# Own token groups loaded and normalised after the conditioning blocks, their squares added on VectorE

**Profile.** The page is one execution under the profiler, slowest core; times in us unless marked ns, Lnnn a source line. Parts: engine busy times, 40 slices in busy tenths (PEclk is TensorE's granted clock), DMA queues, the critical chain, the costliest instruction groups (busy, mean ns, idle before and its releaser), DMA issues.

```text
span 2074.4 us, 37439 instructions; the slowest of 8 cores (2063.9 to 2074.4 us)
## 1 busy us (share of the span) xinstructions
PE 1934.6 (93%) x12674; PEld 1164.7 (56%) x12674; DVE 1375.0 (66%) x2267; ACT 846.0 (41%) x1463; POOL 127.0 (6%) x243
## 2 busy tenths in 40 slices
PE   6675979999999999899999999999998999999994
PEld 5552435556485556566666666665555666666653
DVE  2444887997702348797667667669876666666676
ACT  3326877887411122243342342444431432432431
POOL 0001100010001000000000000000000000000000
PEclk9886989999999999999999999999999999999997
DMA  9989585676838988466666666667788666666663
GB/s 231 253 189 166 101 146 95 122 127 114 177 63 147 216 191 189 90 122 114 113 120 117 112 118 121 112 129 157 139 177 184 123 112 115 120 115 113 120 120 124
DMA packets 55049, 286.01 MB, mean 138 GB/s; under 512 B 6352, under 2 KB 13648, under 8 KB 28496
## 3 DMA queue, kind: packets, MB, share of 16 engines
q0 software_dynamic: 34416, 224.15, 62.3%
q1 hardware_dynamic: 20448, 59.48, 8.5%
HBM read 488.85 MB, written 18.89 MB: 245 GB/s over the span
## 4 chain that ended last, share of the span: by engine, by line
PE 81%; DMA 8%; DVE 6%; issue 3%; ACT 2%; DVEq 0%; SPq 0%; ACTq 0%; POOL 0%; POOLq 0%
PE ps L786 49%; PE ps L541 12%; PE ps L775 8%; PE ps L672 4%; DMA w_ff<-w_ff 2%; PE ps L601 2%; DMA xso<-x_own 2%; DMA xso<-x_oth 1%; DMA w_ada<-w_ada 1%; PE ps L858 1%; PE ps L888 1%; DMA w_out<-w_out 1%; PE ps L663 1%; PE ps L559 1%; PE ps L589 1%
## 5 line engine op out<-in xcount | busy, mean ns | idle before, releaser
L1178 ACT ACTIVATE ps<-ps 128x384 f32<-128x384 f32 x366 | 173.9, 475 | 501.7 <-PE ps L786 501.4
L786 PE MATMUL ps<-h2T,w_ff 128*128 128x384 bf16 x1488 | 264.8, 327 | 8.0 <-ACT aT L1161 3.9
L786 PE MATMUL ps<-aT,w_ff 128*128 128x384 bf16 x1408 | 251.0, 327 | 8.0 <-DMA w_ff<-w_ff 8.0
L786 PEld LDWEIGHTS ps<-h2T,w_ff 128*128 128x128 bf16 x1488 | 145.3, 98 | 106.5 <-issue 11.5
L786 PEld LDWEIGHTS ps<-aT,w_ff 128*128 128x128 bf16 x1408 | 137.7, 98 | 100.9 <-issue 10.8
L1697 DVE SCALAR_TENSOR_TENSOR xA<-ps,modT,xA 128x384 f32<-128x384 f32 (+2 forms) x244 | 118.9, 509 | 99.5 <-PE ps L786 52.2
L786 PE MATMUL ps<-h2S,wS 128*128 128x384 bf16 x992 | 182.2, 327 | 0.4 <-DVE h2S L1616 0.4
L786 PE MATMUL ps<-aS,wS 128*128 128x384 bf16 x960 | 175.9, 326 | 0.0
L1161 ACT ACTIVATE aT<-ps 128x384 bf16<-128x384 f32 x256 | 124.4, 489 | 53.8 <-DVE ps L1665 29.5
L1672 DVE TENSOR_TENSOR ps<-ps,rest 128x384 f32<-128x384 f32 x124 | 69.8, 566 | 108.5 <-PE ps L786 72.2
L1839 POOL DMA_DIRECT2D w_ff<-w_ff x128 | 67.6, 528 | 1141.3 <-PE ps L786 1034.3
(11 more groups left out here) (188 smaller groups left out, 3037.2 us busy)
## 6 DMA issues: line engine op xcount, KB each, us to landing
w_ff<-w_ff POOLq DMA_DIRECT2D x128, 1024.0 KB, 8.4
w_ada<-w_ada POOLq DMA_DIRECT2D x48, 1024.0 KB, 13.7
w_out<-w_out POOLq DMA_DIRECT2D x16, 1024.0 KB, 13.2
xso<-x_own SPq DMA_DIRECT2D x6, 2048.0 KB, 19.7
xso<-x_oth SPq DMA_DIRECT2D x4, 2048.0 KB, 24.3
xA<-x_res SPq DMA_DIRECT2D x16, 384.0 KB, 18.8
xB<-x_res SPq DMA_DIRECT2D x16, 384.0 KB, 33.7
x1s<-xB SPq DMA_DIRECT2D x16, 384.0 KB, 3.6
```

The lines of the kernel that those rows point to most:

```text
L786: i = E.matmul(ps(b, HALF), lhsT=aop(x, an)[:, k, :], rhs=bop(x, bn, k), start=first and k == 0, stop=k == 7, skip_group_check=not first)
L1178: i = E.activation(out=ps(b, HALF), in_=ps(bank_of(x, frm), HALF), func=AF.Identity)
```

**Timings so far.**

| what | value |
| --- | --- |
| time, median of 3 runs | 2078.04 us (2077.49 to 2078.41) |
| span of the profiled execution, slowest core (core 3) | 2074.4 us |
| spans of the 8 cores | 2063.9 to 2074.4 us |
| TensorE busy | 1934.6 us (93%) |
| VectorE busy | 1375.0 us (66%) |
| ScalarE busy | 846.0 us (41%) |
| matmuls that sum squares in the opening (320, line 601) | 82.1 us |
| 0 to 191 us: TensorE, VectorE, ScalarE busy; DMA share | 127.35, 74.63, 78.33 us; 0.95 |
| 191 to 304 us: TensorE, VectorE, ScalarE busy; DMA share | 91.41, 96.82, 85.81 us; 0.79 |

**Computes.**

```python
shift1, scale1, gate1, shift2, scale2, gate2 = split(silu(cond) @ w_ada + b_ada, 6)
h = rmsnorm(x, norm1_g) * (1 + scale1) + shift1      # D_MODEL = 2048
proj = h @ w_in                                      # y_rg, x_rg, u, v: 1024 columns each
xc = centred_conv4(x_rg)
hf, hb = forward and backward gated linear scans over tokens(xc)
x = x + gate1 * (concat(gelu(y_rg) * (hf + hb), chunk_mlp(u, v)) @ w_out)
x = x + gate2 * (relu(rmsnorm(x, norm2_g) * (1 + scale2) + shift2 @ w_ff1) ** 2 @ w_ff2)
return rmsnorm(x, final_g), last scan states
```

**Modification.** Only the four groups of the other half are loaded and normalised in the opening, with the first four conditioning blocks between them; the other twelve blocks follow, with three heads' `w_x` multiplied as they come. The six own groups are loaded once block ("ada", 0, 6) has landed, and are squared, summed and normalised one in each of the steps 0 to 5 of the other half. For all ten groups VectorE adds the four quarters of the squares, and TensorE sums over partitions with 4 matmuls. The last third of the own tokens is scaled on VectorE, the first two on ScalarE. `own_tile` of head 0 moves to step 5, that of head 1 to step 6, the late conditioning blocks to steps 3 to 7. Buffers and the layout of `hT` are moved to suit, and the first gate weights of the own heads wait for the last own group and the convolution of step 5.

```diff
-OPEN_MODS = (0, 1, 1, 1, 1, 1, 1, 1, 2, 2)
-LATE_MODS = (1, 2, 1, 1, 1, 1, 1, 0)
+OPEN_MODS = 4
+LATE_MODS = (0, 0, 0, 1, 1, 2, 2, 2)
 V_FIRST = (range(0, 2), (2,), (3,), (4,), (5,))
-GOW_AFTER = (("ada", 2, 5), ("ada", 3, 3), ("ada", 3, 5), ("ada", 3, 7), ("ada", 4, 1), ("y", 6), ("y", 7))
+GOW_AFTER = (("x", 1), ("ada", 3, 3), ("ada", 3, 5), ("ada", 3, 7), ("ada", 4, 1), ("y", 6), ("y", 7))
...
-                for h in range(2):
+                for h in range(3):
                     for t, (a, n_) in enumerate(XT):
                         if c == 0:
+                            if t == 0:
+                                E.wait_ge(wx_in[h], 16)
                             xb[h, t] = open_bank(h * 2 + t, "xo", h, t)
                         i = E.matmul(ps(xb[h, t], n_), lhsT=wx[h][:, c, :], rhs=hTo[:, c, a:a + n_], start=c == 0, stop=c == 15)
                         if c == 15:
                             i.then_inc(bk.full[xb[h, t]], 1)
             xdone[0] = upto
 
-        wx = None
-        seen = []
-        for i_ in range(10):
-            b = open_bank(4 + i_ % 2, "ss", i_)
-            for k in range(4):
-                E.wait_ge(sq_done.h, sq_done.at(i_, k))
-                for c in range(4):
-                    i = E.matmul(ps(b, 256), lhsT=ones_f[:, :], rhs=sqo[k % 2][:, c * 256:(c + 1) * 256],
-                                 start=k + c == 0, stop=k * 4 + c == 15)
-                if k < 3:
-                    i.then_inc(sq_read.h, sq_read.up(i_, k))
-                else:
-                    i.then_inc(bk.full[b], 1)
-            if i_ == 3:
-                wx = [take(("xo", h)) for h in range(2)]
-            for v, k in open_at[i_]:
-                mod_block(v, k)
-                seen.append((v, k))
-            if i_ >= 4:
-                x_progress(known_chunks(seen[:-1]))
-        for v, k in open_rest:
-            mod_block(v, k)
-            x_progress(known_chunks(seen))
-            seen.append((v, k))
+        for i_ in range(4):
+            b = open_bank(6, "ss", i_)
+            E.wait_ge(sq_added.h, sq_added.at(i_, 2))
+            for c in range(4):
+                i = E.matmul(ps(b, 256), lhsT=ones_f[:, :], rhs=sqo[0][:, c * 256:(c + 1) * 256], start=c == 0, stop=c == 3)
+            i.then_inc(bk.full[b], 1)
+            mod_block(*open_mods[i_])
+        for n in range(OPEN_MODS, 16):
+            mod_block(*open_mods[n])
+            x_progress(known_chunks(open_mods[:n]))
         x_progress(16)
-        for h in range(2):
-            b = open_bank(4 + h, "xo", h, 2)
+        for h, b in enumerate((6, 0, 1)):
+            open_bank(b, "xo", h, 2)
             product(b, lambda c: wx[h][:, c, :], lambda c: hTo[:, c, 1024:1026], 2).then_inc(bk.full[b], 1)
-            leave_at_bank(("xo", h), b)
...
+        def own_sums(g):
+            b = open_bank(None, "ss", 4 + g)
+            E.wait_ge(sq_added.h, sq_added.at(4 + g, 2))
+            for c in range(4):
+                i = E.matmul(ps(b, 256), lhsT=ones_f[:, :], rhs=sqo[0][:, c * 256:(c + 1) * 256], start=c == 0, stop=c == 3)
+            i.then_inc(bk.full[b], 1)
...
+        oth_x(3)
         oth_te(0)
-        oth_x(2)
+        oth_x(4)
         oth_te(1)
-        oth_x(3)
+        oth_x(5)
         xw = None
         for h in range(8):
             if h + 2 < 8:
                 oth_te(h + 2)
-            if h + 4 < 8:
-                oth_x(h + 4)
-            if h == 2:
+            if h < 6:
+                own_sums(h)
+            if h + 6 < 8:
+                oth_x(h + 6)
+            if h == 5:
                 xw = take(("x", 0))
-                E.wait_ge(own_scaled.h, own_scaled.at(15))
-            if 2 <= h < 5:
-                b = own_tile("x", 0, h - 2, xw)
-            if h == 4:
+                for t in range(3):
+                    if t < 2:
+                        E.wait_ge(own_scaled.h, own_scaled.at(t, 15))
+                    else:
+                        E.wait_ge(last_scaled.h, last_scaled.at(15))
+                    b = own_tile("x", 0, t, xw)
                 leave_at_bank(("x", 0), b)
-            if h == 5:
-                own_tiles("x", 1)
             if h == 6:
                 own_gates(0, 0)
+                own_tiles("x", 1)
...
+        def squares(i_):
+            E.wait_ge(xso_in[i_], 16)
             for k in range(4):
-                if k >= 2:
-                    E.wait_ge(sq_read.h, sq_read.at(i_, k - 2))
-                elif k == 0 and i_ > 0:
-                    E.wait_ge(sq_read.h, sq_read.at(i_ - 1, 2))
-                E.activation(out=sqo[k % 2][:, :].rearrange("p (c t) -> p c t", c=4), in_=xso[i_ % 3][:, 4 * k:4 * k + 4, :],
+                q = (0, 1, 2, 1)[k]
+                if i_ > 0 and k == 0:
+                    sb, su = bk.of("ss", i_ - 1)
+                    E.wait_ge(bk.full[sb], su)
+                elif k == 3:
+                    E.wait_ge(sq_added.h, sq_added.at(i_, 0))
+                E.activation(out=sqo[q][:, :].rearrange("p (c t) -> p c t", c=4), in_=xso[i_][:, 4 * k:4 * k + 4, :],
                              func=AF.Square).then_inc(sq_done.h, sq_done.up(i_, k))
+
+        def root(i_):
             b = await_bank("ss", i_)
             if i_ == 0:
                 E.wait_ge(xn_done.h, xn_done.at("tail"))
             elif i_ >= 2:
                 E.wait_ge(xn_done.h, xn_done.at(i_ - 2, 8))
             E.activation(out=rso[i_ % 2][:, :], in_=ps(b, 256), func=AF.Sqrt, bias=cst[:, 0:1], scale=1.0 / DM).then_inc(bk.free[b], 1)
...
+        for i_ in range(4):
+            squares(i_)
+            root(i_)
...
+        oth_ev(2)
         oth_te(0)
-        oth_ev(2)
+        oth_ev(3)
         oth_te(1)
+        oth_ev(4)
         oth_sqrt(0)
-        scale_own(scaled, 16)
-        oth_ev(3)
         for h in range(8):
             if h + 2 < 8:
                 oth_te(h + 2)
+            if h == 0:
+                oth_ev(5)
+            if h < 6:
+                squares(4 + h)
             if h + 1 < 8:
                 oth_sqrt(h + 1)
-            if h + 4 < 8:
-                oth_ev(h + 4)
-            if 2 <= h < 5:
-                own_xt(0, h - 2)
+            if h < 6:
+                root(4 + h)
+            if h + 6 < 8:
+                oth_ev(h + 6)
+            if 2 <= h < 6:
+                scale_own(h // 2 - 1, h % 2 * 8, h % 2 * 8 + 8)
             if h == 5:
                 for t in range(3):
-                    own_xt(1, t)
+                    own_xt(0, t)
             if h == 6:
                 own_gates(0, 0)
             if h == 7:
+                for t in range(3):
+                    own_xt(1, t)
...
+        def add_squares(i_):
+            for n, k in enumerate((1, 2, 3)):
+                E.wait_ge(sq_done.h, sq_done.at(i_, k))
+                if n:
+                    E.wait_ge(sq_added.h, sq_added.at(i_, n - 1))
+                E.tensor_tensor(out=sqo[0][:, :], in0=sqo[0][:, :], in1=sqo[(0, 1, 2, 1)[k]][:, :], op=ALU.add).then_inc(sq_added.h, sq_added.up(i_, n))
+
+        def normalise(i_):
+            r_ = rso[i_ % 2]
+            dst = GROUPS[i_][1]
             b, u = bk.of("ss", i_)
             E.wait_ge(bk.free[b], u)
             E.reciprocal(out=r_[:, :], in_=r_[:, :]).then_inc(xn_done.h, xn_done.up(i_, "r"))
             E.wait_ge(xn_done.h, xn_done.at(i_, "r"))
             for c0 in (0, 8):
-                E.tensor_tensor(out=dst[:, c0:c0 + 8, a:a + 256], in0=xs[:, c0:c0 + 8, :], in1=mid(r_[:, :], 8),
+                if i_ >= 4 and c0:
+                    E.wait_ge(xn_done.h, xn_done.at(i_, 0))
+                E.tensor_tensor(out=dst[:, c0:c0 + 8, :], in0=xso[i_][:, c0:c0 + 8, :], in1=mid(r_[:, :], 8),
                                 op=ALU.mult).then_inc(xn_done.h, xn_done.up(i_, c0))
-            for m in open_at[i_]:
-                mod_add(*m)
-                seen.append(m)
-            if i_ >= 4:
-                if i_ == 4:
-                    E.wait_ge(xn_done.h, xn_done.at(3, 8))
-                scale_oth(scaled, known_chunks(seen))
-                scaled = known_chunks(seen)
-        for m in open_rest:
-            mod_add(*m)
-            seen.append(m)
-            scale_oth(scaled, known_chunks(seen))
-            scaled = known_chunks(seen)
+
+        scaled = 0
+        for i_ in range(4):
+            add_squares(i_)
+            normalise(i_)
+            mod_add(*open_mods[i_])
+        E.wait_ge(xn_done.h, xn_done.at(3, 8))
+        for n in range(OPEN_MODS, 17):
+            scale_oth(scaled, known_chunks(open_mods[:n]))
+            scaled = known_chunks(open_mods[:n])
+            if n < 16:
+                mod_add(*open_mods[n])
+
+        def scale_last():
+            E.wait_ge(xn_done.h, xn_done.at(9, 8))
+            for c in range(16):
+                E.tensor_scalar(out=own_h(c, 2), in0=own_h(c, 2), scalar1=ec(s1, 0, c, 1), scalar2=ec(modT, 0, c, 1),
```

(127 more changed lines are left out.)

**Estimate beforehand.** Loads were taken to bound the kernel to 191 us, VectorE and ScalarE to 304, TensorE after. First convolution at 150 and 162 us of VectorE work put own heads at 330, 26 us later: 2104 us, range 2078 to 2126.

**Outcome.** New time over old: 1.0402, so slower.

The changed kernel takes 2166.57 us (median of 4 runs, 2165.36 to 2168.17) against 2078.22 us for the kernel before on the same chip: ratio 1.0402, 95% interval 1.0355 to 1.0449. It is slower by 88 us where the prediction had 26. One of the four runs of the kernel before took 2095.33 us; by the two medians alone the ratio is 1.0425.

A forecast was written before the change was run, and what follows sets the result against it.

The forecast's parts named there:

- I put the first convolution at 150 us instead of 191: Opening: six token groups leaving save 38 us, a third `w_x` gives back 3; other half's first convolution at 150, not 191.
- 10 us more of VectorE work per group, 65 us in all with the scaling: Steps of the other half: additions, reciprocal and products 10.0 us per own group, 60 for six, plus about 5 for scaling.
- At 100% that ends at 312, at the old 86% at 338. I take 330: Before own heads start: 162 us of VectorE work, ending at 312 if fully busy, 338 at 86%; 330 taken, 26 after 304.
- Nothing behind it gives this back: From `own_tiles("x", 2)` on, TensorE is nearly full, so the 26 us later start goes into the time.

**Why the prediction had the side right and the size wrong.**

**The main cause.** The change took the six own groups out of an opening that was bound by loads, where VectorE was busy 74 of 191 us, and put them into steps in which VectorE had been busy 69.1 of 77.9 us. These steps, from the first to the seventh scan of the other half, became 154.2 us. Of the 76.3 us more, 56.0 are VectorE work and 20.4 VectorE waiting for other engines. The work and the chain of waits are limits of their own, close to each other.

Of the six steps (31.4, 25.5, 26.6, 21.9, 22.2 and 26.5 us, each with 20.8 to 21.0 us of VectorE work) the fourth and fifth are nearly full of VectorE's work; the others wait in a chain that goes from engine to engine. With all work kept but that chain untied (the next convolution ahead of the additions, the sum and the normalisation of a group one step later), the second and third steps too took 22.05 us each, nearly full of VectorE work; before the change most steps took about 12. As a whole the untied kernel was slower all the same, since its last step took 40.3 us. With the chain kept, and 33.8 us of VectorE and 32.1 us of ScalarE work taken out, the stretch was still 122.6 us. That is why each remedy alone did so little: without the additions it stayed at 156 us, with less VectorE work it went to 139. What part of the chain is TensorE's clock is open: the granted clock in the stretch was 0.61, and 0.91 before, and its sums and projections are links of the chain.

**"I put the first convolution at 150 us instead of 191", a gain of 41 us: mis-sized.** The first convolution started at 162.8, a gain of 28. Of the 13 us between, 6 are the prediction's own sum: 191 less 38 for the six groups and 3 more for a third `w_x` is 156, not 150. The other 7 are the own groups, which are released while the last conditioning blocks land and take DMA time from these: with the own groups held back until the weights of head 5 of the other half had landed, the convolution started at 155.5. Up to that moment the token groups' queue had taken 26.4 us of the DMA engines' time (17.0% of 155.4), against 41.0 us up to the first convolution in the changed kernel (25.2% of 162.7). That 155.5 comes so near to 156 is in part luck: up to the first convolution the weights' queue took 10 us more there than before the change, not 3, and the DMA engines stood idle 8 us less.

**10 us more of VectorE work per group, 65 us in all with the scaling: right.** Additions, reciprocals and products measured 60.0 us, the scaling of the last third 5.3. The Trainium skill (VectorE: DVE Perf Modes, "The perf-mode tier table") gives a float32 `tensor_tensor` over 2048 elements 2293 ns; the trace agrees, with 2292 for these products.

**"At 100% that ends at 312, at the old 86% at 338. I take 330": the step that failed.** From the first convolution at 150 on, 162 us of VectorE work were to be done before the own heads start. The step carried VectorE's density (its busy share, 86%) over to steps with another order of work. From the first convolution of the other half to the third own projection (`own_tiles("x", 2)`, behind which TensorE is nearly full) VectorE was busy 172.2 of 233.5 us, 74%, so that 180 us were forecast and 233.5 came. Of the 53.5, 10 are work (162 against 172 us; the second own convolution and the next gates' preparation now fall into this time) and the rest idle time, 61 us where the forecast left 18.

The idle time lies in three places. Ahead of the first scan VectorE idled 18.2 us, and this stretch became 11.8 us longer: 4.0 in front of the first gates, since TensorE's order has a projection of 9.1 us ahead of them; 6.7 up to the second gates, since the next projection waited 6.2 us for an accumulator bank that ScalarE empties only behind the first gates; and 1.1 behind those. In the steps it idled 29.2 us by the chain: ScalarE's gates of one head, then its squares, VectorE's additions, TensorE's sum and projection, the gates of the next head, 26 us for the round of the second step. TensorE's sums waited 80.6 us for the additions in it; before the change TensorE waited 22 us for anything from 190 to 304 us. Behind the steps it idled 14.1 us, and this stretch became 32.1 us longer: the convolution of own head 0 (7.4 us), its gates, the projection of own head 1 (11.8 us) and a wait for a load of `w_x` (13.1 us) follow one another. With the late conditioning blocks put back to the earlier steps that wait was gone and the third own projection started 13.1 us earlier, but the time of that run is too uncertain to say what it is worth. The rest of this stretch was not tried.

**"Nothing behind it gives this back": right.** The third own projection came 92.1 us later, and the span grew by 92.2.

**The additions were priced but not judged apart.** On the kernel before, with the own groups in the opening, they alone made it 0.74% slower (0.58 to 0.89%): a round of squares, three additions, sum, root, reciprocal and products took some 15 us per group, and the first convolution started at 206.2 instead of 190.9. In the moved arrangement, leaving them out gained nothing (ratio 1.0439, 1.0418 to 1.0460, against 1.0402, 1.0355 to 1.0449), since TensorE's 16 matmuls then stand in the same chain. So the 88 us are a loss by the move.

**What occupancy did not tell.** The Trainium skill (Perfetto Trace Analysis, "Identifying the Most-Contended Engine") says to improve the engine with the highest occupancy first. In the six steps VectorE was busy longest, 125.0 of 154.2 us. Taking 33.4 us of its work out shortened them, but by 15.1 us only. The Trainium skill (Perfetto Trace Analysis, "Optimization Strategy") also asks for the gaps on that engine and what blocks it, and there the trace agrees: 17.3 us of VectorE's idle time ended with ScalarE's squares.

**What to carry to other kernels.**

Before work is moved out of a stage, look at what the stage that takes it has free: here VectorE had 8.8 of 77.9 us, 60 us came, and the stretch grew by 76.3 us. The added busy time was not the whole price here, so write down, engine by engine, what each new instruction makes the next ones wait for, and see whether a round through all engines closes that is longer than the busiest engine's work. When two limits lie close together, an experiment on one alone looks like a refutation, so take away both, or read the length of the single steps in the trace instead of the whole time: here two of the six already stood at VectorE's limit in the changed kernel, before any experiment.

**What was unexpected of the hardware.**

The four float32 matmuls of a sum over partitions (eight records in a trace) took 1.98 us at some places and 3.76 us at others, as a run with the additions alone put on the kernel before shows (windows, columns: busy us of PE, PEld, DVE, ACT, POOL; granted TensorE clock; DMA share; GB/s). In their two windows, the second and the fourth line, the granted clock of TensorE is 1.00 and 0.50, the levels of 2.4 and 1.2 GHz; ahead of the fast one TensorE had been at work on projections (3.22 of 6.8 us busy), ahead of the slow one it had hardly worked (1.40 of 10.2 us). So where the shorter sum came after idle time of TensorE, part of its saving was lost again: 16 matmuls had taken 8.2 us on average before (82.1 us for ten groups), and 4 of them took 3.75 us in the steps of the changed kernel, not a quarter of 8.2.

```profile
98.00:104.80 6.80, 3.22 (x8) 1.02 (x8) 6.54 (x9) 1.06 (x1) 0.00 (x0) 0.66 1.02 199
104.80:107.00 2.20, 2.10 (x20) 1.84 (x21) 0.00 (x0) 0.00 (x0) 0.00 (x0) 1.00 1.00 313
108.00:118.20 10.20, 1.40 (x7) 0.42 (x5) 9.69 (x8) 3.38 (x4) 0.53 (x1) 0.74 0.88 178
118.20:122.10 3.90, 3.85 (x18) 2.98 (x19) 0.00 (x0) 0.00 (x0) 0.00 (x0) 0.50 0.96 290
```

A memset of a 128x2048 bf16 tile on VectorE took 1.77 us, only a quarter less than the product of two float32 operands that it replaced (2.29), and VectorE stood idle for 0.6 us ahead of each (7.1 us for twelve).
